# Recurrent block: the first gates inside the first half, the reciprocal by an exponential and a Newton step, all products on VectorE

### What does this kernel compute?

```python
def rglru(x, h0, w_a, b_a, w_i, b_i, lam):
    r = jax.nn.sigmoid(block_diag(xf, w_a) + b_a)
    i = jax.nn.sigmoid(block_diag(xf, w_i) + b_i)
    log_a = -RG_C * r * jax.nn.softplus(-lam)
    a = jnp.exp(log_a)
    u = jnp.sqrt(-jnp.expm1(2.0 * log_a)) * (i * xf)
    # scan over positions: h = a_t * h + u_t

def recurrent_block(xn, h0, buf0, w_in, conv_w, conv_b, w_a, b_a, w_i, b_i, lam, w_o):
    proj = xn @ w_in
    xb, yb = proj[..., :D_RNN], proj[..., D_RNN:]
    xc, new_buf = causal_dwconv(xb, buf0, conv_w, conv_b)
    hs, h_last = rglru(xc, h0, w_a, b_a, w_i, b_i, lam)
    return (jax.nn.gelu(yb, approximate=True) * hs) @ w_o, h_last, new_buf
```

### What does the change do?

The recurrence begins from r = (1 + exp(-2y))/2, where th = tanh(y): ScalarE computes the exponential from the first tanh, in a new tile `r1_of[a]`, and VectorE adds one step, r <- ((1+th) r - 2) r, which gives -1/(1+th). The decay and its products with the state are on VectorE; GpSimd keeps the copies and the gate weights' loads. Gates 0 and 1 stand ahead of the first half's groups 6 and 7 on TensorE, and recurrence 0 stands between the last two convolutions on VectorE. The loops over the first half end one turn earlier, and the first turn of the second half stands outside its loop. `GATE_STEPS` is 11, and `gneg` holds the columns times -2.

```diff
-            def gate_pairs(i, more):
-                for a in range(2):
...
-                    pool.tensor_tensor(aa[:, :, :], ta_of[a][:, :, :], r1[:, :, :], ALU.mult).then_inc(s.decay, 1)
...
-                    pool.tensor_tensor(aa[:, :, :], r1[:, :, :], aa[:, :, :], ALU.subtract).then_inc(s.decay, 1)
...
-                    pool.tensor_tensor(aa[:, :, S:T], aa[:, :, S:T], h0, ALU.mult).then_inc(s.decay, 1)
...
+            def gate_columns(n):
+                a = n % 2
+                columns(gp[:, a, :, :], PT_GATE, GATE_ROWS, KT, 2 * n).then_inc(s.gate_par, 1)
+                lam2 = PT[:, PT_GATE + 2 * KT + 2 * n:PT_GATE + 2 * KT + 2 * n + 2]
+                pool.tensor_scalar(gneg[:, a, :], lam2, -2.0, None, ALU.mult).then_inc(s.gate_par, 1)
...
+            conv_columns(6)
+            for n in range(2):
+                gate_columns(n)
+            conv_tail(6)
+            conv_columns(7)
...
             def gate_tanhs(i, b):
...
                 for m in range(2):
                     act.wait_ge(s.gate_tanh, i * 8 + (4 * b + m + 1))
+                    act.activation(r1_of[a][:, m, :], ta[:, m, :], ACT.Exp, scale=gneg[:, a, m:m + 1],
+                                   bias=gneg[:, a, m:m + 1]).then_inc(s.gate_exp, 1)
+                for m in range(2):
                     act.activation(ta[:, m, :], ta[:, m, :], ACT.Tanh, scale=gp[:, a, 2, m:m + 1],
...
             gate_tanhs(0, 0)
             gate_root(0, 0)
+            for c in range(4):
+                split(C_RGX + 28 + c)
             gate_tanhs(0, 1)
+            for c in range(4, 8):
+                split(C_RGX + 28 + c)
...
+                dve.wait_ge(s.gate_exp, i * 4 + (2 * a + 2))
+                step(dve.tensor_scalar(r1[:, :, :], r1[:, :, :], 1.0, 0.5, ALU.add, ALU.mult))
                 dve.wait_ge(s.gate_th, i * 4 + (2 * a + 2))
-                step(dve.tensor_scalar(r1[:, :, :], ta[:, :, :], 1.0, None, ALU.add))
-                dve.wait_ge(s.gate_step, step0 + 1)
-                step(dve.reciprocal(r1[:, :, :], r1[:, :, :]))
                 step(dve.scalar_tensor_tensor(out=ti[:, :, :], in0=ti[:, :, :], scalar=1.0,
                                               in1=f[:, ds(tile, 2), :], op0=ALU.add, op1=ALU.mult))
-                dve.wait_ge(s.gate_step, step0 + 3)
+                after(1)
+                step(dve.scalar_tensor_tensor(out=aa[:, :, :], in0=ta[:, :, :], scalar=1.0, in1=r1[:, :, :],
+                                              op0=ALU.add, op1=ALU.mult))
+                after(3)
+                step(dve.scalar_tensor_tensor(out=r1[:, :, :], in0=aa[:, :, :], scalar=-2.0, in1=r1[:, :, :],
+                                              op0=ALU.add, op1=ALU.mult))
+                after(4)
+                step(dve.scalar_tensor_tensor(out=aa[:, :, :], in0=ta[:, :, :], scalar=-1.0, in1=r1[:, :, :],
+                                              op0=ALU.add, op1=ALU.mult))
                 step(dve.tensor_tensor(ti[:, :, :], ti[:, :, :], r1[:, :, :], ALU.mult))
-                dve.wait_ge(s.gate_step, step0 + 4)
+                after(5)
+                step(dve.tensor_tensor(aa[:, :, S:T], aa[:, :, S:T], h0, ALU.mult))
+                after(6)
                 dve.wait_ge(s.gate_root, i * 2 + (a + 1))
-                step(dve.tensor_tensor(ti[:, :, :], ti[:, :, :], sq[:, :, :], ALU.mult))
-                dve.wait_ge(s.gate_step, step0 + 5)
-                dve.wait_ge(s.decay, i * 6 + (3 * a + 3))
+                step(dve.scalar_tensor_tensor(out=ti[:, :, :], in0=ti[:, :, :], scalar=-1.0, in1=sq[:, :, :],
+                                              op0=ALU.mult, op1=ALU.mult))
+                after(8)
...
-            recurrence(0, 0)
+            conv_pairs(3, between=lambda: recurrence(0, 0))
...
-            with pe.Fori(1, 4) as i:
+            with pe.Fori(1, 3) as i:
...
             for b in range(2):
                 pe.wait_ge(s.conv_step, 14 * (b + 1))
                 gates(0, b)
+                group(4 * b, 4, b, xnh, xnl, xn(XN_0), g_off=6, c_off=24)
+            for a in range(2):
+                pe.wait_ge(s.conv_step, 14 * (a + 3))
+                gelu_pair(0, a)
             pe.wait_ge(s.conv_step, 14 * 8)
-            with pe.Fori(0, 3) as i:
+            with pe.Fori(1, 3) as i:
```

More of the change, by code:

```diff
@@ L109 @@
 PAR_STEPS = 19
+GATE_STEPS = 11
 SQ_STEPS = 1 + 2 * (KT // 2 - 2)
@@ L210, in build @@
                  sb("ti_odd", [P, 2, far], F32, rf_at)[:, :, 0:T])
-        r1 = sb("r1", [P, 2, T], F32, free_at + 4 * TILE2)
+        r1_of = (sb("r1_even", [P, 2, T], F32, free_at + 4 * TILE2),
+                 sb("r1_odd", [P, 2, T], F32, h_at + (2 * KT - 2) * T * 4))
         aa = sb("aa", [P, 2, T], F32, free_at + 5 * TILE2)
@@ L217, in build @@
         gp = sb("gp", [P, 2, GATE_ROWS, 2], F32, ff_at + T * 4 + 256)
+        gneg = sb("gneg", [P, 2, 2], F32, ff_at + T * 4 + 448)
         cT = sb("cT", [P, LT, T], F32, free_at)
@@ L325, in build @@
         s.ht_saved = sem("ht_saved")
-        s.decay = sem("decay")
+        s.gate_exp = sem("gate_exp")
         s.c_step = sem("c_step")
@@ L625, in gate_weights, with conv_columns, conv_tail @@
                     pool.dma_start(gw[:, a, 2 * e:2 * e + 2, :], src).then_inc(s.gw_loaded[a], 16)
-            def gate_columns(i, a):
-                columns(gp[:, a, :, :], PT_GATE, GATE_ROWS, KT, i * 4 + 2 * a).then_inc(s.gate_par, 1)
-            def gate_pairs(i, more):
-                for a in range(2):
[L633 to L636, removed]
-                    pool.tensor_tensor(aa[:, :, :], ta_of[a][:, :, :], r1[:, :, :], ALU.mult).then_inc(s.decay, 1)
-                    pool.wait_ge(s.decay, i * 6 + (3 * a + 1))
-                    pool.tensor_tensor(aa[:, :, :], r1[:, :, :], aa[:, :, :], ALU.subtract).then_inc(s.decay, 1)
-                    pool.wait_ge(s.decay, i * 6 + (3 * a + 2))
-                    h0 = gp[:, a, 3:3 + NB, :].rearrange("p b m -> p m b")
-                    pool.tensor_tensor(aa[:, :, S:T], aa[:, :, S:T], h0, ALU.mult).then_inc(s.decay, 1)
[L643 to L652, removed]
+            def gate_columns(n):
[3 more added lines that the diff above has]
+                pool.tensor_scalar(gneg[:, a, :], lam2, -2.0, None, ALU.mult).then_inc(s.gate_par, 1)
+            def conv_columns(i):
                 columns(cwr[:, :, :], PT_RG, RG_ROWS, KT, i * 2).then_inc(s.cw_ready, 1)
+            def conv_tail(i):
                 pool.wait_ge(s.acc_read, i * 2 + 2)
@@ L656, in _ @@
                 pool.wait_ge(s.conv_step, i * 14 + 14)
-            pool.wait_ge(s.par_step, PAR_STEPS)
[L658 to L662, removed]
+            pool.wait_ge(s.pt_ready, 6)
+            for n in range(2):
+                gate_weights(0, n)
+            with pool.Fori(0, 6) as i:
+                conv_columns(i)
+                conv_tail(i)
+            pool.wait_ge(s.par_step, PAR_STEPS)
+            conv_columns(6)
+            for n in range(2):
+                gate_columns(n)
+            conv_tail(6)
+            conv_columns(7)
+            for n in range(2):
+                pool.wait_ge(s.gates, n + 1)
+                gate_weights(1, n)
+            conv_tail(7)
+            for n in range(8):
+                pool.wait_ge(s.gate_step, GATE_STEPS * (n + 1))
+                pool.tensor_copy(h_tail[:, 2 * n:2 * n + 2, :], f[:, 2 * n:2 * n + 2, S - 1:T])\
+                    .then_inc(s.ht_saved, 1)
+                if n + 2 < 8:
+                    gate_columns(n + 2)
+                if n + 4 < 8:
+                    pool.wait_ge(s.gates, n + 3)
+                    gate_weights(n // 2 + 2, n % 2)
             def squares(b, g0):
@@ L780, in _ @@
                 split(C_RGX + c)
-            with act.Fori(1, 4) as i:
+            with act.Fori(1, 3) as i:
                 for c in range(8):
@@ L788, in gate_tanhs @@
                 act.wait_ge(s.gates, i * 2 + (b + 1))
-                act.wait_ge(s.gate_par, i * 2 + (b + 1))
+                act.wait_ge(s.gate_par, i * 4 + 2 * (b + 1))
                 if b >= 2:
-                    act.wait_ge(s.gate_step, i * 16 + 8 * (b - 1))
+                    act.wait_ge(s.gate_step, i * (2 * GATE_STEPS) + GATE_STEPS * (b - 1))
                 for m in range(2):
@@ L805, in gate_root @@
                 if b:
-                    act.wait_ge(s.gate_step, i * 16 + 8 * b)
+                    act.wait_ge(s.gate_step, i * (2 * GATE_STEPS) + GATE_STEPS * b)
                 act.activation(sq[:, :, :], ta_of[b % 2][:, :, :], ACT.Sqrt).then_inc(s.gate_root, 1)
@@ L1138, in _, with conv_pairs @@
             inverse(N_X0, rx)
-            def conv_pairs(i, leads=(0, 1)):
+            def conv_pairs(i, leads=(0, 1), between=None):
                 for a in range(2):
+                    if a and between:
+                        between()
                     if a in leads:
@@ L1181, in _ @@
             assert par[0] == PAR_STEPS
-            with dve.Fori(1, 4) as i:
```

(8 more changed lines are left out.)

### Where does the old version spend its time?

How to read it: one execution, slowest core, us unless ns; L and a number is a source line. 1 busy time by engine, 2 the same in 40 slices (tenths; PEclk the granted TensorE clock), 3 DMA queues, 4 the chain that set the end, 5 groups by cost and what they waited for, 6 DMA issues and landing times.

```text
span 2684.2 us, 54325 instructions
## 1 busy us (share of the span) xinstructions
PE 2520.8 (94%) x20379; PEld 2450.0 (91%) x20379; DVE 1647.9 (61%) x2621; ACT 1101.7 (41%) x1515; POOL 254.5 (9%) x339
## 2 busy tenths in 40 slices
PE   5989978999999999997889889978999999999998
PEld 5988978999999999997879668978999999999997
DVE  5889567664566556656863445467664566556654
ACT  4367444443343334434532323344443344334433
POOL 1033130000000000013120000130000000000012
PEclk8999989999999999998997989889999999999999
DMA  6544544555555555554532631444555555555552
GB/s 210 183 131 141 177 137 142 179 180 180 174 178 188 181 181 179 179 181 117 154 101 94 173 94 48 133 133 144 178 179 183 173 177 188 184 180 178 178 184 71
DMA packets 435810, 425.57 MB, mean 159 GB/s; under 512 B 37308, under 2 KB 424468, under 8 KB 435432
## 3 DMA queue, kind: packets, MB, share of 16 engines
q1 hardware_dynamic: 432088, 415.63, 48.8%
q0 software_dynamic: 3200, 6.06, 0.7%
q10 hardware_dynamic: 432, 2.66, 0.3%
HBM read 420.86 MB, written 3.95 MB: 158 GB/s over the span
## 4 chain that ended last, share of the span: by engine, by line
PE 81%; DVE 8%; issue 4%; SPq 3%; POOL 2%; ACT 1%; DMA 0%; DVEq 0%; POOLq 0%; ACTq 0%
PE acc L1577 25%; PE acc L1578 25%; PE acc L1579 25%; DVE f L1266 2%; DVE lo L1044 2%; DVE ssum L1056 1%; SPq L573 1%; SPq L570 1%; SPq L571 1%; PE mis L1901 1%; DVE xnl L1073 1%; ACT hi L720 1%; PE mis L1900 1%; POOL aa L639 0%; POOL aa L637 0%
## 5 line engine op out<-in xcount | busy, mean ns | idle before, releaser
L1044 DVE TENSOR_TENSOR lo<-raw,hi 128x1024 fp32r<-128x1024 f32 x752 | 908.3, 1223 | 811.7 <-ACT hi L720 810.8
L720 ACT ACTIVATE hi<-raw 128x1024 fp32r<-128x1024 f32 x752 | 786.1, 1055 | 908.7 <-PE acc L1579 907.1
L1577 PE MATMUL acc<-xnh,hi 128*128 128x264 f32 x3664 | 1056.4, 288 | 64.6 <-issue 29.8
L1579 PE MATMUL acc<-xnh,lo 128*128 128x264 f32 x3664 | 1052.4, 287 | 0.0
L1578 PE MATMUL acc<-xnl,hi 128*128 128x264 f32 x3664 | 1051.0, 287 | 0.0
L1577 PEld LDWEIGHTS acc<-xnh,hi 128*128 128x128 f32 x3664 | 703.4, 192 | 70.5 <-issue 47.0
L1578 PEld LDWEIGHTS acc<-xnl,hi 128*128 128x128 f32 x3664 | 703.8, 192 | 0.3
L1579 PEld LDWEIGHTS acc<-xnh,lo 128*128 128x128 f32 x3664 | 699.0, 191 | 0.0
L1577 PE MATMUL acc<-hh,hi 128*128 128x264 f32 x2112 | 601.7, 285 | 0.0
L1579 PE MATMUL acc<-hh,lo 128*128 128x264 f32 x2112 | 601.6, 285 | 0.0
L1578 PE MATMUL acc<-hl,hi 128*128 128x264 f32 x2112 | 600.5, 284 | 0.0
(11 more groups left out here) (302 smaller groups left out, 2033.1 us busy)
## 6 DMA issues: line engine op xcount, KB each, us to landing
raw<-in_w_ffn_g SPq DMA_DIRECT2D x192, 512.0 KB, 4.4
raw<-in_w_ffn_u SPq DMA_DIRECT2D x192, 512.0 KB, 3.6
raw<-in_w_ffn_d SPq DMA_DIRECT2D x192, 512.0 KB, 4.2
raw<-in_w_rg_in SPq DMA_DIRECT2D x64, 512.0 KB, 5.0
raw<-in_w_rg_o SPq DMA_DIRECT2D x32, 512.0 KB, 4.2
raw<-in_w_mla_o SPq DMA_DIRECT2D x32, 512.0 KB, 3.4
cpage_h<-in_cache_kv_latent SPq DMA_DIRECT2D x48, 256.0 KB, 2.5
raw<-in_w_dkv SPq DMA_DIRECT2D x8, 512.0 KB, 3.7
```

Of the source, the lines that this page charges most:

```text
L720: act.activation(hi[:, c % SPLIT, :, 0:n], raw[:, c % RAW, :, 0:n], ACT.Copy).then_inc(s.hi_ready, 1)
L1044: dve.tensor_tensor(lo[:, c % SPLIT, :, 0:n], raw[:, c % RAW, :, 0:n], hi[:, c % SPLIT, :, 0:n].bitcast(F32), ALU.subtract).then_inc(s.lo_ ...
L1577: pe.matmul(out, wh, xh, start=start, stop=False)
L1579: return pe.matmul(out, wl, xh, start=False, stop=stop)
```

### How long did it take before?

| quantity | value |
|---|---|
| time, median of 3 runs | 2687.05 us (2679.49 to 2691.43) |
| the profiled execution's own time | 2686.01 us |
| its span in the profile | 2684.2 us |
| mean granted TensorE clock | 0.966 |
| PE busy | 2520.8 us (94%) |
| DVE busy | 1647.9 us (61%) |
| ACT busy | 1101.7 us (41%) |
| POOL busy | 254.5 us (9%) |

### What did the forecast say?

VectorE was taken to bound the stage before, TensorE after. Some 24 us saved at the stage's end, less 3 us given back for ScalarE, gave 2687 - 21 = 2666 us, between 2657 and 2678.

### Did it help?

New time over old: 0.9925, so faster.

Seven runs each gave 2664.97 us (2658.03 to 2674.68) for the changed kernel and 2682.0 us (2677.57 to 2691.43) for the kernel before. The ratio is 0.9925, with a 95% interval of 0.9913 to 0.9938: faster by about 0.75% (the two medians themselves lie 17.0 us, or 0.64%, apart). The profiled execution took 2665.27 us, with a span of 2663.5 us and a granted clock of 0.967.

What follows compares the result with a forecast made beforehand.

Steps and rivals of the forecast that it cites:

- VectorE was the limit: Stage around the change: VectorE lasts 16.62 us from one reciprocal to the next, over TensorE's 15.20, so TensorE falls behind late.
- The gap of TensorE between the halves: Between the halves before the change: TensorE busy 13.21 us of 21.10 while gates wait for columns and for tanh.
- The recurrence would take 6.2 us, a pair 13.5 us: VectorE's new recurrence: some 6.2 us with waits, 3.1 us less, so a pair needs about 13.5 us, under TensorE's 15.20.
- The change removes both the reciprocal and GpSimd's products: VectorE's recurrence: the 3.45 us reciprocal and GpSimd's three products go; the product beside GpSimd falls from 1.73 to about 0.7.
- TensorE's work would set the end, 144.8 us, with 3 us given back to ScalarE: Stage end: ten groups and eight gates from 118.0 to about 263, some 24 us less; 3 us given back for ScalarE.
- The chain of ScalarE would tie at 15.2 us a pair: ScalarE, with two exponentials: a pair's root, tanhs, splits and evacuation come to about 15.2 us, a tie.
- The way to the other side: ScalarE rival: two further 1.28 us table loads per exponential beside a tanh, 17.8 us a pair, 2701 us; slower 0.05.
- The later stages would keep their length: Stages after the changed one: no change in length claimed.
- The total: Whole kernel: 2687 - 21 = 2666 us, between 2657 and 2678; faster by over 0.5% at 0.76.

### Why was the prediction right, and where its sizes were off?

The main cause is the shorter recurrence on VectorE. The stage, from the end of the sixth group of the first half to the start of the output projection, took 169.1 us before and 149.5 after. With the new arithmetic alone it took 158.1 us, 11.0 less; with the new placement of the gates alone 166.7, 2.4 less; with both 19.6 less, and 11.0 + 2.4 is only 13.4. What TensorE did in the stage, in each kernel's profile (us, and the granted clock):

| kernel | time | stage | waits for gates | waits for low parts | busy | clock |
|---|---|---|---|---|---|---|
| before (7 and 13 runs) | 2682.0, 2685.78 | 169.1 | 7.9 | 9.0 | 152.2 | 0.95 |
| changed | 2664.97 | 149.5 | 0 | 3.9 | 145.7 | 1.00 |
| new arithmetic, old placement | 2672.54 | 158.1 | 8.2 | 1.4 | 148.6 | 0.98 |
| old arithmetic, new placement | 2681.27 | 166.7 | 0 | 14.7 | 152.0 | 0.96 |
| changed, with the reciprocal back | 2670.71 | 152.7 | 0 | 4.9 | 147.6 | 0.99 |
| changed, with GpSimd's products back | 2668.53 | 156.7 | 0 | 8.4 | 148.3 | 0.99 |

Waits and busy time add up to each stage within 0.2 us, so the rows show where the placement's gain went. With the old arithmetic it removed 7.9 us of waiting for the gates, and 5.7 us came back as waiting for VectorE's low parts, as VectorE needs 16.7 us for a pair there. With the new arithmetic it removed 8.2 us, 2.5 came back, and the clock gave 2.9. So the placement is worth 2.4 us of the stage in the one case and 8.6 in the other. The times of whole runs are too coarse to confirm the difference: by them it is worth 4.5 us (interval about 2 to 7) and 7.6 (the difference of two medians).

- **VectorE was the limit.** The prediction set its 16.62 us a pair against TensorE's 15.20. That held: with the old arithmetic put back and the gates left in their new place, TensorE waited 14.7 us for VectorE's low parts, and the kernel took 2681.27 us against 2685.78 before (ratio 0.9983). The gap of TensorE between the halves was filled there as well, and 5.7 of its 7.9 us came back as waiting further on.
- **The recurrence would take 6.2 us, a pair 13.5 us.** Measured were 6.0 us, and 13.4 without the wait for ScalarE. The product was priced at 0.7 us and measured 0.70. The five fused operations were priced at 0.64 each and took 0.70 to 0.71; the sum held all the same, as records that do not depend on each other overlap by some 0.08 us (201.40, 202.02). With GpSimd's products put back alone, a fused operation took 1.62 us beside them, and the scan waited 1.51 us for the decay. The Trainium skill's page "SBUF — State Buffer", section "Who interferes with whom", says that a VectorE instruction with two SBUF inputs contends with a GpSimd instruction that reads SBUF. The traces agree: 1.73 us before, 0.70 after for the same product.
- **The change removes both the reciprocal and GpSimd's products.** With the reciprocal alone back the stage took 152.7 us, 3.2 more than changed; with GpSimd's products alone back 156.7, 7.2 more; with both back 166.7, 17.2 more. Either one alone leaves a pair near 15.3 to 15.6 us, about TensorE's own pace; together they bring it to 16.7, and every pair is then late. So taking out either one gains most of the 17.2 us (10.0 or 14.0). In whole runs the intervals of these two kernels (0.9923 to 0.9956 and 0.9919 to 0.9958 of the time before) overlap that of the changed one (0.9913 to 0.9938), so what the second half adds rests on the profiles.
- **TensorE's work would set the end, 144.8 us, with 3 us given back to ScalarE.** The stage took 149.5 us, so 4.7 us were given back: this term was mis-sized by 1.7 us. TensorE's busy time, 145.7 us at a clock of 1.00, is near the sum, and it runs without a pause from 116.8 to 238.8. The other 3.9 us are waits for low parts ahead of the last two groups, which have no gates and want their splits every 11.6 us. The first, 2.7 us, is ScalarE's: VectorE had waited 2.0 us for it. The second, 1.2 us, is VectorE's own: 13.1 us lie between its two rounds of splits there. For that the prediction had no term: it held the 13.5 us of a pair against the 15.20 of a group with gates only.
- **The chain of ScalarE would tie at 15.2 us a pair.** From one table load of the root to the next it measured 15.68 and 15.40 us (170.16, 185.84, 201.24), but 2.2 and 1.9 us of that are waits for VectorE, which in turn waits 2.0 us a pair for ScalarE. So the two engines hold each other at about 15.5 us a pair, a little over TensorE's 15.20, and TensorE is not yet held up by it while the gates last. An exponential took 0.62 us, and the two of a pair stand between the tanhs without a load. The timeline of ScalarE in the kernel after:

```profile
185.84 1.28 ACT L817 ACT_TABLE_LOAD   x1 [1.09 <-DVE hl L1098]
187.14 0.65 ACT L817 ACTIVATE sq<-ta_odd 128x528 f32<-128x528 f32 x1
187.81 1.28 ACT L800 ACT_TABLE_LOAD   x1
189.10 0.85 ACT L800 ACTIVATE ta_even<-mis,gp 128x264 f32<-128x264 f32 x2
189.84 0.85 ACT L803 ACTIVATE ti_even<-mis,gp 128x264 f32<-128x264 f32 x2
190.57 1.11 ACT L807 ACTIVATE r_even<-ta_even,gneg 128x264 f32<-128x264 f32 x2
191.57 1.11 ACT L810 ACTIVATE ta_even<-ta_even,gp 128x264 f32<-128x264 f32 x2
192.57 3.90 ACT L727 ACTIVATE hi<-raw 128x1024 fp32r<-128x1024 f32 x4
...
201.24 1.28 ACT L817 ACT_TABLE_LOAD   x1 [0.67 <-DVE hl L1098]
```

- **The way to the other side was two further table loads a pair.** It did not come: tanh, exponential and tanh follow one another on one load of 1.28 us, and the stage has 22 loads before and after. The Trainium skill's page "ScalarE: Activation LUTs", section "Table sets: the hidden batching unit", lists tanh in the set of the exponential; the trace agrees. The Trainium skill's page "ScalarE: Activation LUTs", section "What ACT_TABLE_LOAD costs", gives about 1283 ns for the load itself and about 2.66 us for a whole switch, a drain included. The trace agrees on the load, 1.28 us, and shows no further time: the root ends at 187.79, the load follows at 187.81, and the tanh at 189.10. The price of this rival, 2701 us, can't be followed to its end: eight pairs at 1.18 us more make 9.4 us over the 2687, and no row shows the rest.
- **The later stages would keep their length.** They did: 2397.1 and 2397.2 us. That they agree so closely is in part chance, as the same stretch took 2393.1 to 2401.5 us in the other four profiles.
- **The total.** 2666 us was forecast and 2664.97 measured, but part of that agreement is luck. The forecast took 21 us off 2687 us; the medians of seven runs each lie 17.0 us apart (2682.0 and 2664.97), and the two profiles 20.7. In those the stage gave 19.6 us, and 1.2 us ahead of it came on top. These follow neither part of the change: the stage starts at 118.0 to 118.5 us before, with the arithmetic put back and with the placement put back, and at 116.5 to 116.8 in the other three kernels. Their cause was not tested.

### What carries over to other kernels?

Work out each engine's time per turn of a pipelined stage, and shorten the longest one first: an idle stretch of another engine is worth little while that one has work queued behind it (2.4 us of the stage here), and far more afterwards (8.6 us). When two parts of a chain each push it over the pace of the next engine, taking out either gets most of the way, so test them one by one before judging each by its own duration. Look at the last turns by themselves: here TensorE had less to do in them, and the delays hidden until then came out, 3.9 us.

### What did the runs show of the hardware?

- A product or fused operation over 128x528 float32 with two SBUF inputs takes 0.70 to 0.71 us on VectorE alone (0.64 to 0.65 just behind a reciprocal) and 1.59 to 1.73 us, once 2.14, beside GpSimd's products. With the decay put back on GpSimd, one that started at 222.40, just ahead of GpSimd's at 222.45, kept its 0.71 us, and GpSimd's took 1.85 us, where its next of the same size took 1.67.
- VectorE's reciprocal over 128x528 took 3.45 us in each kernel that had it, against 0.70 + 0.71 us for the two fused operations of the Newton step that replaced it (a scalar operation of 0.43 us stands ahead of either), with two exponentials of 0.62 us on ScalarE.
- TensorE's granted clock was 0.84 over the stretch between the halves, where the gates waited, and 1.00 over the same gates and groups once nothing stood between them.
